# A sum of squares moved from bf16 TensorE products to GpSimd adds and one float32 product

**Profile.** How to read it: one execution, slowest core, us unless ns; L and a number is a source line. 1 busy time by engine, 2 the same in 40 slices (tenths; PEclk the granted TensorE clock), 3 DMA queues, 4 the chain that set the end, 5 groups by cost and what they waited for, 6 DMA issues and landing times.

```text
span 3023.3 us, 48572 instructions; the slowest of 8 cores (3002.3 to 3023.3 us)
## 1 busy us (share of the span) xinstructions
PE 2840.7 (94%) x17778; PEld 1381.9 (46%) x17778; DVE 1476.2 (49%) x2743; ACT 1354.4 (45%) x2262; POOL 133.8 (4%) x207
## 2 busy tenths in 40 slices
PE   6899999999788799999999799999999999999997
PEld 3444444444233344444456444444444444444444
DVE  2655464654788535565578564311214564212225
ACT  4545344343999653344432125343335445333353
POOL 1000000000000000000013100000000000000000
PEclk8999999999899899999999899999999999999998
DMA  9205123132000613232024914113114004113002
GB/s 189 53 7 91 29 63 68 57 74 49 1 1 3 99 19 67 52 73 52 33 101 139 105 8 84 29 29 56 24 33 78 1 3 85 29 29 56 1 1 115
DMA packets 90509, 157.73 MB, mean 52 GB/s; under 512 B 28684, under 2 KB 33060, under 8 KB 88232
## 3 DMA queue, kind: packets, MB, share of 16 engines
q0 software_dynamic: 48576, 92.54, 19.2%
q1 hardware_dynamic: 41704, 62.09, 7.1%
HBM read 218.25 MB, written 28.88 MB: 82 GB/s over the span
## 4 chain that ended last, share of the span: by engine, by line
PE 81%; DVE 8%; issue 5%; ACT 4%; DMA 2%; POOL 0%; DVEq 0%; ACTq 0%; POOLq 0%; SPq 0%
PE ps L804 74%; PE ps L1170 2%; DMA W<-w_in_a 2%; DVE p_tab L1812 1%; PE ps L1209 1%; PE ps L1218 1%; DVE xn_l_t L1787 1%; PE ps L808 1%; DVE p_tt L1812 1%; DVE p_tab L1818 1%; DVE xc L2287 0%; PE ps L962 0%; PE ps L1184 0%; ACT L1338 0%; DVE p_tab L1815 0%
## 5 line engine op out<-in xcount | busy, mean ns | idle before, releaser
L804 PE MATMUL ps<-hb_l,W 128*128 128x512 bf16 (+1 forms) x5120 | 936.6, 343 | 23.1 <-DVE x L1799 18.9
L804 PE MATMUL ps<-xn_l_t,W 128*128 128x512 bf16 (+1 forms) x5120 | 943.0, 343 | 11.1 <-ACT rl L1405 4.7
L1799 DVE TENSOR_TENSOR x<-ps,x 128x512 f32<-128x512 f32 (+1 forms) x720 | 423.1, 597 | 1016.3 <-PE ps L804 1013.9
L1405 ACT ACTIVATE rl<-ps 128x512 f32<-128x512 f32 (+1 forms) x640 | 331.7, 518 | 931.5 <-PE ps L804 921.9
L804 PEld LDWEIGHTS ps<-hb_l,W 128*128 128x128 bf16 x5120 | 433.2, 98 | 513.2 <-issue 35.5
L804 PEld LDWEIGHTS ps<-xn_l_t,W 128*128 128x128 bf16 x5120 | 435.7, 98 | 500.0 <-issue 21.5
L1410 ACT ACTIVATE hb_l<-rl 128x512 bf16<-128x512 f32 (+1 forms) x640 | 355.1, 555 | 60.0 <-ACT rl L1405 1.5
L804 PE MATMUL ps<-xnT,W 128*128 128x512 bf16 (+1 forms) x1280 | 233.6, 343 | 8.1 <-ACT vg L1494 3.2
L1342 ACT ACTIVATE sq<-x 128x4096 bf16<-128x4096 f32 (+5 forms) x51 | 136.5, 2677 | 98.6 <-DVE x L1799 44.0
L804 PEld LDWEIGHTS ps<-xnT,W 128*128 128x128 bf16 x1280 | 108.4, 98 | 131.6 <-issue 12.6
L1787 DVE SCALAR_TENSOR_TENSOR xn_l_t<-x,gains,rs 128x512 bf16<-128x512 f32 (+1 forms) x160 | 92.8, 653 | 143.3 <-ACT rs L1356 143.3
(11 more groups left out here) (254 smaller groups left out, 2129.3 us busy)
## 6 DMA issues: line engine op xcount, KB each, us to landing
W<-w_ff POOLq DMA_DIRECT2D x64, 1024.0 KB, 12.8
xin<-xp SPq DMA_DIRECT2D x16, 512.0 KB, 6.7
W<-w_in_a POOLq DMA_DIRECT2D x8, 1024.0 KB, 14.3
t_scr<-p_tab SPq DMA_DIRECT2D x8, 1024.0 KB, 4.1
c_tab<-t_scr SPq DMA_DIRECT2D x8, 1024.0 KB, 7.5
y_p<-yo SPq DMA_DIRECT2D x16, 512.0 KB, 3.1
c_kc<-w_scr SPq DMA_DIRECT2D x8, 768.0 KB, 4.4
W<-w_out_a POOLq DMA_DIRECT2D x4, 1024.0 KB, 13.6
```

The source lines that it names most:

```text
L804: ins = pe.matmul(out, lhsT=l_, rhs=r_, start=(i == 0), stop=(i == n - 1))
L1405: act.activation(out=rl[:, :w], in_=ps[:, bk, :w], func=AF.Relu).then_inc(a_free, 1)
L1799: dve.tensor_tensor(x[:, oc, t0:t0 + w], ps[:, bk, :w], x[:, oc, t0:t0 + w], ALU.add).then_inc(d_free, 1)
```

**Timings so far.**

- time, median of 3: 3028.92 us (3024.43 to 3478.16)
- the profiled execution's own time: 3024.34 us
- span of its slowest core: 3023.3 us (cores 3002.3 to 3023.3)
- TensorE busy: 2840.7 us, 94%
- DVE busy: 1476.2 us, 49%
- ScalarE busy: 1354.4 us, 45%
- GpSimd busy: 133.8 us, 4%
- share of L804 (products) in the chain that ended last: 74%
- products with ones for the norms: 360, 76.0 us

**Task.**

```python
def rmsnorm(x, g):
    xf = x.astype(jnp.float32)
    y = xf * lax.rsqrt(jnp.mean(xf * xf, axis=-1, keepdims=True) + EPS)
    return (y * g.astype(jnp.float32)).astype(x.dtype)

def sqrelu_ffn(h, w1, w2):                      # 1024 -> 4096 -> 1024
    return jnp.square(jax.nn.relu(h @ w1)) @ w2

for layer in range(4):                          # mixer 0: gMLP, 1: RG-LRU, 2: S5, 3: gMLP again
    x = x + mixer[layer](rmsnorm(x, norm_mix[layer]))
    x = x + sqrelu_ffn(rmsnorm(x, norm_ffn[layer]), w1[layer], w2[layer])
y = rmsnorm(x, norm_f)
```

**Modification.** For 15 norms of 512 rows, listed in `NSUM`, GpSimd adds the eight planes of `sq` in float32 into the `rs` tile of that norm, in seven adds of which each waits for the one before. TensorE then makes one float32 product of ones with that sum, and ScalarE goes on as before. In an FFN the products of tiles 2 and 3 move from behind the fourth to behind the eighth output block; in the gMLP stages the norm of the tile after next moves behind the output projection `out(t)`, and GpSimd's sums are placed between its powers and its weight loads. DVE adds two residual blocks ahead of an FFN norm and two behind it.

```diff
--- before.py
+++ after.py
@@ -47,6 +47,11 @@
 
 
 AHEAD = {16: 0, 17: 1, 18: 2}
+
+
+NSUM = [M0["mix0"] + 2, M0["mix0"] + 3, M0["ffn0"], M0["ffn0"] + 2, M0["ffn0"] + 3,
+        M0["ffn1"] + 2, M0["ffn1"] + 3, M0["ffn2"], M0["ffn2"] + 2, M0["ffn2"] + 3,
+        M0["mix3"] + 2, M0["mix3"] + 3, M0["ffn3"], M0["ffn3"] + 2, M0["ffn3"] + 3]
 
 
 def sgu_a(j, base, t):
@@ -206,6 +211,7 @@
     s_w = [sem("s_w%d" % i) for i in range(4)]
     s_stage = sem("s_stage")
     s_sq, s_rs, s_xn = sem("s_sq"), sem("s_rs"), sem("s_xn")
+    s_ns, s_psum = sem("s_ns"), sem("s_psum")
     s_act, s_dve = sem("s_act"), sem("s_dve")
     NCONST = 13
 
@@ -526,6 +532,19 @@
                 pool.dma_start(out=w_tile(k)[:, 4 * hh:4 * hh + 4, :],
                                in_=src[:, 4 * hh:4 * hh + 4, :]).then_inc(s_w[k % 4], 16)
 
+    def pool_sum(m):
+
+        pool.wait_ge(s_sq, m + 1)
+        pool.wait_ge(s_xn, m - 1)
+        acc_ = rs[m % 2]
+        pool.tensor_tensor(acc_[:], sq[:, 0, :], sq[:, 1, :], ALU.add).then_inc(s_psum, 1)
+        for c in range(2, 8):
+            k = 7 * NSUM.index(m) + c - 1
+            pool.wait_ge(s_psum, k)
+            pool.tensor_tensor(acc_[:], acc_[:], sq[:, c, :], ALU.add).then_inc(s_psum if c < 7 else s_ns, 1)
+            if c == 7:
+                pool.sem_inc(s_psum, 1)
+
     def pool_sgu(j, first=0, last=17):
         for i, (t, ch, cn) in list(enumerate(CHUNKS))[first:last]:
             pool.wait_ge(s_ms, 17 * j + i + 1)
@@ -581,12 +600,21 @@
         pool.wait_ge(s_w[0], 32)
         pool_weights(2, 3)
         pool_sgu(0, 0, 8)
+        pool_sum(M0["mix0"] + 2)
 
         pool.wait_ge(a_full, A0["mix0"] + 54)
         pool.wait_ge(d_full, load_d(15))
         pool_weights(3, 4)
-        pool_sgu(0, 8)
-        pool_weights(4, 14)
+        pool_sgu(0, 8, 12)
+        pool_sum(M0["mix0"] + 3)
+        pool_sgu(0, 12, 16)
+        pool_sum(M0["ffn0"])
+        pool_sgu(0, 16)
+        pool_weights(4, 6)
+        pool_weights(6, 7)
+        pool_sum(M0["ffn0"] + 2)
+        pool_sum(M0["ffn0"] + 3)
+        pool_weights(7, 14)
         begin(pool, "mix1")
         pool.wait_ge(s_rz, 1)
         for wt, nm in [(r_Wa, "w_a"), (r_Wx, "w_x")]:
@@ -595,11 +623,30 @@
                 with nc.allow_non_contiguous_dma(reason="block diagonal"):
                     pool.dma_start(out=wt[64 * h2:64 * h2 + 64, :, 64 * h2:64 * h2 + 64],
                                    in_=srcv[h2]).then_inc(s_rw, 16)
-        pool_weights(14, 23)
+        pool_weights(14, 18)
+        pool_sum(M0["ffn1"] + 2)
+        pool_sum(M0["ffn1"] + 3)
+        pool_weights(18, 23)
         pool_s5()
-        pool_weights(25, 37)
-        pool_sgu(1)
-        pool_weights(37, 44)
+        pool_weights(25, 26)
+        pool.wait_ge(d_full, D0["mix2"] + 50)
+        pool_sum(M0["ffn2"])
+        pool_weights(26, 29)
+        pool_sum(M0["ffn2"] + 2)
+        pool_sum(M0["ffn2"] + 3)
+        pool_weights(29, 37)
+        pool_sgu(1, 0, 8)
+        pool_sum(M0["mix3"] + 2)
+        pool_sgu(1, 8, 12)
+        pool_sum(M0["mix3"] + 3)
+        pool_sgu(1, 12, 16)
+        pool_sum(M0["ffn3"])
+        pool_sgu(1, 16)
+        pool_weights(37, 39)
+        pool_weights(39, 40)
+        pool_sum(M0["ffn3"] + 2)
+        pool_sum(M0["ffn3"] + 3)
+        pool_weights(40, 44)
 
 
 
@@ -808,6 +855,11 @@
             return pe.transpose(ps[:cols, bank, col0:col0 + rows], in_ap, ident[:rows, :rows])
 
         def norm(m, n):
+            if m in NSUM:
+                pe.wait_ge(s_ns, NSUM.index(m) + 1)
+                bk = A.fill()
+                pe.matmul(ps[:, bk, :n], lhsT=onesf[:, :], rhs=rs[m % 2][:, :n], start=True, stop=True).then_inc(a_full, 1)
+                return
             pe.wait_ge(s_sq, m + 1)
             bk = A.fill()
             acc(ps[:, bk, :n], [(onesb[:, :], sq[:, c, :n]) for c in range(8)], a_full)
@@ -885,7 +937,7 @@
                     bk = A.fill()
                     acc(ps[:, bk, :w], [(W1[:, kc, fc * 128:(fc + 1) * 128], f_xn[l][t][:, kc, :w])
                                         for kc in range(8)], a_full)
-                    if q == 0 and t < 4 and fc == (4 if l == 1 and t == 0 else 3):
+                    if q == 0 and t < 4 and fc == ((4 if l == 1 else 3), 7, 7, 3)[t]:
                         norm(M0[st] + t + 1, TILES[t + 1][1])
 
             ff1(0)
@@ -1002,10 +1054,10 @@
                 mix(t, 3)
                 v(t + 1, 2)
                 v(t + 1, 3)
-                norm(M0[st] + t + 2, TILES[t + 2][1])
+                if t == 2:
+                    norm(M0[st] + 4, 64)
                 out(t)
-                if t == 2:
-                    norm(M0["ffn%d" % l], 512)
+                norm(M0["ffn%d" % l] if t == 2 else M0[st] + t + 2, 512)
                 u(t + 1)
                 if j == 0 and t == 0:
                     load(3)
@@ -2053,9 +2105,10 @@
                 if n == 1 and l in (0, 3):
 
                     dve.wait_ge(s_vout, 16 if l == 0 else 32)
+                resid(n % 5, 0, 2)
                 if n < 3:
                     norm_t(n + 2)
-                resid(n % 5, 0, 4)
+                resid(n % 5, 2, 4)
                 if chunk_at(l, n, 1) is not None:
                     prep_within(chunk_at(l, n, 1))
                 if n == 18 and l in (0, 2):
```

**Effect.** The kernel now needs 0.74% more time.

The kernel after the change takes 3049.49 us (median; lowest 3048.63 us) against 3028.92 us: ratio 1.0074, 95% interval 1.0045 to 1.0104, so it is about 22 us slower. (The ratios here, and the medians of cores over timed executions, leave out executions in which the cores of one die ran at a visibly lower clock, which happens to every kernel.)

The account below looks back on a forecast made before the run. TensorE, busy for 94% of the span, was taken to bound the kernel where the change acts. Fifteen norms giving 13 to 17 us, less 2 to 4 us, made about 12 us: 3017 us, range 3005 to 3031 us.

Parts of the forecast that it names:

- Gain of the product: On TensorE, one float32 product of 0.58 to 0.87 us replaces eight of 1.75 us: 0.9 to 1.2 us a norm.
- Length of the adds: On GpSimd, seven chained adds per norm at 0.65 to 1.1 us each, 4.5 to 8 us a norm.
- Ends of mix0 and mix3: Sums ahead of ffn0 and ffn3: 6.4 us free ahead of ffn0; each may give back 1 to 2 us.
- The FFNs: Tile 2 has 9 us free for its sum, tile 3 more; DVE's normalisation still ends inside 14 us of output products.
- The order: New places of the norms among the output blocks and projections: the prediction put down no cost for them.
- The strongest way to the other side: Adds over 1.5 us each, 11 us a norm; TensorE waits 2 to 5 us at ten or more norms: about 3045 us.

**Why the prediction was wrong.**

The forecast was 3017 us, 12 us faster; the kernel became 22 us slower (ratio 1.0074, 1.0045 to 1.0104). The main cause is that GpSimd's adds for an FFN's tile 3 ran at once with DVE's scaling of tile 2 and slowed it from 5.39 to 9.87 us. DVE's residual adds stand behind that scaling, four PSUM banks filled, and TensorE idled 4.42 us in each of the four FFNs, then ran 1.7 us longer at the lower clock. With the start of those four sums held back until the scaling was done, and nothing else changed, the time fell by 24.4 us, to 3025.1 us, and the scaling took 5.38 us again.

- **Gain of the product: right, at its lower end.** It was put at 0.9 to 1.2 us a norm. The float32 product holds TensorE for 0.86 us (1076.34 to 1077.20 us in ffn1) against 1.73 us for the eight, so 0.87 us a norm and 13 us in all. (0.58 us, scaled up from float32 products of 128 columns, was too short.) With adds and waits kept and the eight products put back, two norms in a stretch of mix3 where TensorE waits for no sum took 1.8 us more. The Trainium skill says that true FP32 takes four passes through the array (page "FP8 and Floating Point Precision", section "TensorE Precision Notes"); the trace agrees, 0.86 us being four times the 0.216 us of a bf16 product.
- **Length of the adds: too small.** They were estimated at 0.65 to 1.1 us each and 4.5 to 8 us a norm, from instructions with one input. An add took 1.15 us alone, 1.30 us from start to start as each waits for the one before, and a sum 8.94 us with DVE idle. The Trainium skill gives about 2.5 cycles an element for two inputs (page "GPSIMD Engine Reference", section "Instruction dispatch"), and 1.2 GHz for that engine (page "Trainium Architecture — The Big Picture", section "The five engines, in one table"); that makes an estimate of 1.07 us for 512 elements, 7% under the measured 1.15 us.
- **Ends of mix0 and mix3: right place, wrong size.** There the sum for the first norm of the next FFN has the least free time, and 1 to 2 us were allowed at each. The sum took 9.7 us where 6.4 us were free (0.8 us of it because DVE worked beside it), TensorE waited 3.6 us, and at the lower clock behind it lost 0 to 3.4 us more. With the usual 1.7 us that is 5.3 us each. With the first norms of ffn0, ffn2 and ffn3 back on bf16 products the kernel with the held-back sums was 9.3 us faster.
- **The FFNs: the step that failed.** It was said that the free 9 us and more would hide the sums there, and that DVE's normalisation "still ends inside the 14 us of output products". The first held: TensorE waited for no sum in an FFN. The second took DVE's 5.4 us as given and so put the price of the overlap at nothing. It asked only whether the scaled input would be ready in time (in ffn1 it was, at 1091.4 us, for products at 1097.29 us), not what stands behind the scaling in DVE's order, nor whether DVE keeps its pace beside GpSimd. The runs showed 6.1 us lost in each FFN.
- **The order: almost no cost.** Nothing was put down for the norms' new places. Alone, with no adds and no float32 product, the order gave a ratio of 1.0000 (0.9982 to 1.0017) with the same scaling at 5.38 us and no break in the FFN's products. It costs 1.44 us in mix3, where TensorE now waits for ScalarE on every core.
- **The strongest way to the other side** named 3045 us, near the measured time, but by adds of over 1.5 us each and TensorE waiting for sums at ten or more norms. An add alone took 1.15 us and TensorE waited for a sum at two norms, so the nearness of the number is luck.

The terms, corrected: 13 us gained by the products, 4 x 6.1 = 24.5 us lost in the FFNs, 2 x 5.3 = 10.6 us lost at the ends of mix0 and mix3, 1.4 us lost by the order in mix3, net 23.5 us lost. The metric rose by 22 us, but that it agrees so well is partly luck. The median core lost 32.5 us in the timed executions and 35 us in the profiled ones. Of the 35 us, 4.9 us are idle time in mix2, 1.3 us lie ahead of the first sum, and the other 5 us or so are small delays, among them a lower-clock stretch of 3.4 us late in ffn0 on six cores (two before), whose cause was not tested.

**What to carry to other kernels.**

Before work goes to an idle GpSimd, look up which DVE instructions run in the same microseconds and whether they read two operands from SBUF; then ask which buffers wait behind them, since a DVE that is only half busy can still be the one that frees TensorE's banks. Take GpSimd's duration from a row with the same number of inputs. If the shared stretch can't be avoided by place, one longer wait can do it: here holding back four sums, which still ended 9 us ahead of their products, was worth 24 us. With the sums ahead of ffn0, ffn2 and ffn3 taken out as well, a loss of 0.7% became a gain of 0.5% by the slowest core, though of only 2.3 us by the median core. Compare both when the change in question is small.

**What the runs showed of the hardware.**

**DVE and GpSimd slow one another, but only for some DVE instructions.** Two views of the line with DVE's scalings of the FFN input (`xn_l_t`, from x and the reciprocal root in rs) on core 5 in ffn1, with GpSimd's adds beside them and with these held back until the scaling is done (min/median/max ns):

```profile
L1839 DVE SCALAR_TENSOR_TENSOR xn_l_t<-x,gains,rs x8: 744/1634/1642, 1081.5 to 1089.8; 128x512 bf16<-128x512 f32 x8
```
```profile
L1839 DVE SCALAR_TENSOR_TENSOR xn_l_t<-x,gains,rs x8: 741/742/744, 1075.1 to 1079.7; 128x512 bf16<-128x512 f32 x8
```

The last five of the eight lie beside GpSimd's adds; each takes 1.64 us where it takes 0.74 us alone, and GpSimd's adds beside them take 1.42 us instead of 1.15 us. The residual add, which reads one operand from PSUM, was not slowed: over the eight cores of the kernel after, 160 of them that lay wholly within an add of GpSimd had a median of 0.68 us, and the 5,360 that lay clear of all had 0.69 us. The Trainium skill says it so: "A DVE instruction with two SBUF inputs contends with a GpSimd instruction that reads SBUF", while one with at most one SBUF input, outside the two-port modes, does not (page "SBUF — State Buffer", section "Who interferes with whom"), and the trace agrees in both cases. Of DVE's two-port modes the same section says that the engine that issues second blocks fully. Whether these scalings use such a mode no run here shows; the two take turns with one pair every 1.56 us (scalings at 1083.52, 1085.08, 1086.64 us). Alone they need 0.66 and 1.30 us from start to start, 1.96 us together, so a part of each overlaps.

**Idle time in mix2 differs from core to core within one execution.** Two views of TensorE: its waits in the kernel before on core 1, and the timeline of core 0 with the new order alone (no adds, no float32 product), where TensorE makes the same products.

```profile
PE ps L1170 <- issue: 9.6, 1, 9.6
```
```profile
1729.39 1.04 PE L1208 MATMUL ps<-c_u,W 128*128 128x512 bf16 x2 [9.33 <-issue]
```

At the first products of mix2's gate TensorE stands still and the profile names no releaser. In the kernel before this was 3.2 to 9.6 us on cores 1, 3 and 7, while the others stood still for at most 2.6 us at any one place between 1690 and 1760 us; with the order alone it was 4.3 to 12.0 us on six cores. The kernel after has such a wait of 2.6 to 8.8 us on six cores at other products of mix2 close by. With the order alone the median core of the profile is 9 us later behind mix2 than before, while the ratio of the timed executions is 1.0000; so a delay that appears in mix2 was not put down to the change. What TensorE waits for there stays open, and whether the kernels differ in it on the whole does too.
